# The low half of a weight tile, subtracted on GpSimd in pieces of 512 columns

**Profiler page.** How to read it: one execution, slowest core, us unless ns; L and a number is a source line. 1 busy time by engine, 2 the same in 40 slices (tenths; PEclk the granted TensorE clock), 3 DMA queues, 4 the chain that set the end, 5 groups by cost and what they waited for, 6 DMA issues and landing times.

```text
span 2991.0 us, 44134 instructions
## 1 busy us (share of the span) xinstructions
PE 2855.5 (95%) x18104; PEld 2237.7 (75%) x18104; DVE 1725.8 (58%) x2265; ACT 694.4 (23%) x1185; POOL 1544.7 (52%) x940
## 2 busy tenths in 40 slices
PE   3999998999999999989999989999999999899998
PEld 2766776888877767778888767777777777688786
DVE  5688877666335764464443375675466547472352
ACT  2344311100013442111000124233323333210001
POOL 2424567677755234565666634344434434556663
PEclk8999999999999999999999999999999999999999
DMA  7523543244323111232223211112112212222221
GB/s 258 142 88 127 178 169 136 110 150 147 141 99 91 34 59 64 71 113 85 93 96 106 96 64 54 53 68 66 47 60 67 68 52 67 78 79 97 92 99 57
DMA packets 100031, 285.45 MB, mean 95 GB/s; under 512 B 25998, under 2 KB 33934, under 8 KB 99598
## 3 DMA queue, kind: packets, MB, share of 16 engines
q1 hardware_dynamic: 83232, 274.75, 26.6%
q10 hardware_dynamic: 16622, 8.21, 1.3%
HBM read 280.76 MB, written 6.06 MB: 96 GB/s over the span
## 4 chain that ended last, share of the span: by engine, by line
PE 85%; DVE 10%; issue 2%; ACT 1%; DMA 1%; DVEq 0%; POOL 0%; ACTq 0%; POOLq 0%
PE ps L325 24%; PE ps L327 23%; PE ps L326 22%; PE ps L1206 3%; PE ps L1035 3%; PE ps L1045 2%; PE ps L1055 2%; PE ps L1251 1%; DVE dB L1930 1%; DVE mg L1559 1%; DMA raw<-in_weights_dram 1%; DVE kkB L1938 1%; PE ps L1348 1%; DVE raw L1450 1%; DVE vB L1874 1%
## 5 line engine op out<-in xcount | busy, mean ns | idle before, releaser
L525 POOL CAST wR<-raw 128x1024 fp32r<-128x1024 f32 (+3 forms) x468 | 496.8, 1061 | 1375.2 <-PE ps L327 1269.6
L527 POOL TENSOR_TENSOR wR<-raw,wR 128x1024 fp32r<-128x1024 f32 (+3 forms) x468 | 1053.0, 2250 | 37.5
L325 PE MATMUL ps<-hR,wR 128*128 128x512 f32 x2320 | 945.3, 407 | 58.6 <-DVE hR L1494 54.8
L327 PE MATMUL ps<-hR,wR 128*128 128x512 f32 x2320 | 910.7, 393 | 0.0
L326 PE MATMUL ps<-hR,wR 128*128 128x512 f32 x2320 | 910.7, 393 | 0.0
L325 PEld LDWEIGHTS ps<-hR,wR 128*128 128x128 f32 x2320 | 439.2, 189 | 175.3 <-issue 84.9
L327 PEld LDWEIGHTS ps<-hR,wR 128*128 128x128 f32 x2320 | 438.8, 189 | 94.4
L326 PEld LDWEIGHTS ps<-hR,wR 128*128 128x128 f32 x2320 | 440.1, 190 | 87.3 <-issue 4.8
L1450 DVE CUSTOM_DVE_ANT_0 raw<-raw,cs 128x1024 f32<-128x1024 f32 x96 | 164.5, 1731 | 18.8 <-DMA raw<-in_weights_dram 11.2
L325 PE MATMUL ps<-act_f,wR 128*128 128x512 f32 x352 | 137.9, 392 | 0.0
L327 PE MATMUL ps<-act_f,wR 128*128 128x512 f32 x352 | 137.1, 390 | 0.0
(11 more groups left out here) (358 smaller groups left out, 4125.4 us busy)
## 6 DMA issues: line engine op xcount, KB each, us to landing
raw<-in_weights_dram SPq DMA_DIRECT2D x490, 512.0 KB, 3.3
raw<-in_weights_dram SPq DMA_DIRECT2D x50, 128.0 KB, 2.4
raw<-in_weights_dram SPq DMA_DIRECT2D x16, 256.0 KB, 2.9
bias_copies<-bias_rows ACTq DMA_DIRECT2D x2, 1905.0 KB, 10.0
bias<-bias_copies ACTq DMA_DIRECT2D x16, 224.0 KB, 7.7
xT<-in_x_dram SPq DMA_DIRECT2D x1, 2048.0 KB, 12.1
out_dram<-xT SPq DMA_DIRECT2D x4, 512.0 KB, 2.7
raw<-in_weights_dram SPq DMA_DIRECT2D x4, 192.0 KB, 2.9
```

Of the source, the lines that this page charges most:

```text
L325: mm(out, w_hi, r_hi, start=first, stop=False)
L327: return mm(out, w_lo, r_hi, start=False, stop=last)
L525: nc.gpsimd.tensor_copy(wR[:, u, 0, 0:cols], raw[:, r % RING, 0:cols]).then_inc(hi_done, 1)
L527: nc.gpsimd.tensor_tensor(wR[:, u, 1, 0:cols], raw[:, r % RING, 0:cols], wR[:, u, 0, 0:cols], ALU.subtract).then_inc(tile_ready, 1)
```

**Old kernel.**

| | before |
|---|---|
| device time, median of 3 runs | 2995.93 us (2990.95 to 2996.49) |
| profiled execution, its own time | 2992.76 us |
| its span in the profile | 2991.0 us |
| TensorE matmul, busy | 2855.5 us (95%) |
| VectorE, busy | 1725.8 us (58%) |
| GpSimd, busy | 1544.7 us (52%), 940 instructions |
| ScalarE, busy | 694.4 us (23%) |
| mean granted TensorE clock | 0.985 of full speed |
| the chain that ended last, by engine | PE 85%; DVE 10%; issue 2%; ACT 1%; DMA 1%; DVEq, POOL, ACTq and POOLq 0% each |

**Task.**

```python
D_MODEL, SEQ, DEPTH = 1024, 512, 2
FFN_HIDDEN = -(-8 * D_MODEL // (3 * 256)) * 256        # 2816

# first block, each of 2 layers
    h = rms_norm(x, norm_mix_g) * (1 + sc_m) + sh_m
    proj = h @ w_in
    ...
    merged = (jax.nn.sigmoid(ga) * (o_na @ w_br_na)
              + jax.nn.sigmoid(gb) * (o_mla @ w_br_mla)
              + jax.nn.sigmoid(gc) * (o_gqa @ w_br_gqa))
    x = x + g_m * (merged @ w_out)
    h = rms_norm(x, norm_ffn_g) * (1 + sc_f) + sh_f
    gate, up = jnp.split(h @ ffn_w_gate_up, 2, axis=-1)
    x = x + g_f * ((jax.nn.silu(gate) * up) @ ffn_w_down)

# second block, one layer
        h = rms_norm_2(x, norm1_g[l])
        p = h @ w_in[l]
        ...
        x = x + m @ w_out[l]
        h2 = rms_norm_2(x, norm2_g[l])
        x = x + jnp.square(jax.nn.relu(h2 @ mlp_w1[l])) @ mlp_w2[l]
```

**Change tried.** The subtraction that makes the low half is issued as one instruction per 512 columns (`S` is 512), and the last of them raises `tile_ready`. A tile of 1024 columns gets two instructions in place of one; tiles of 512, 384, 256 or 128 columns keep one.

```diff
@@ -524,8 +524,10 @@
                     pool.wait_ge(tile_used, g - RING + 1)
                 nc.gpsimd.tensor_copy(wR[:, u, 0, 0:cols], raw[:, r % RING, 0:cols]).then_inc(hi_done, 1)
                 pool.wait_ge(hi_done, g + 1)
-                nc.gpsimd.tensor_tensor(wR[:, u, 1, 0:cols], raw[:, r % RING, 0:cols], wR[:, u, 0, 0:cols], ALU.subtract
-                                        ).then_inc(tile_ready, 1)
+                for first in range(0, cols, S):
+                    part = slice(first, min(first + S, cols))
+                    ins = nc.gpsimd.tensor_tensor(wR[:, u, 1, part], raw[:, r % RING, part], wR[:, u, 0, part], ALU.subtract)
+                ins.then_inc(tile_ready, 1)
```

**Effect.** About level: a run takes 0.46% less time than it did.

The kernel with the change took 2979.68 us (median of 5 runs, 2979.21 to 2982.19) against 2994.61 us before (5 runs, 2990.95 to 2996.49). The ratio is 0.9954 with a 95% interval of 0.9943 to 0.9965: 14.9 us faster, a half per cent. The profiled executions have spans of 2977.8 and 2991.0 us, so 13.2 us of it can be looked for in the traces.

What follows compares the result with a forecast made beforehand. The prediction took the kernel to be bound by TensorE where the change acts, with GpSimd's 33 to 113 us of extra work absorbed by its waiting. The sum was 2996 us plus 0 to 1; it predicted 2996 us, range 2989 to 3003.

Steps and rivals of the forecast that it cites:

- Nothing of it lies on the path: At the tile's signal, 0.1 to 0.3 us later but two to three tiles ahead of use: 0 to 1 us counted.
- The picture of a kernel bound by TensorE: Feed-forward window: a 1024-column tile lasts TensorE 5.46 us; GpSimd makes one in 3.63 us and runs ahead.
- the strongest way to the other side: VectorE's 299 us on the chain of waits, 3% longer: end 9 us later, 3005 us; slower by over 0.2%: 0.12.
- The size of the extra work: On GpSimd, one more subtraction instruction for each of 394 tiles: 0.08 to 0.29 us per tile, 33 to 113 us in all.
- It came out of GpSimd's waiting for TensorE: GpSimd's copies waited 1269.6 us for TensorE with the ring of four full; the extra work comes out of that.

**Why the prediction was wrong.**

**What was forecast.** No change: 2996 us, with a range from 2989 to 3003 us, and a chance of 0.04 for faster. Measured were 2979.68 us against 2994.61 us before, a ratio of 0.9954 (0.9943 to 0.9965).

**The main cause.** A GpSimd subtraction reads SBUF, and a VectorE instruction that needs what it holds stands still until it is over. One subtraction of 1024 columns lasts 2.4 us, one of 512 about 1.3 us, so VectorE gets in sooner. In the stages where TensorE waits for VectorE this becomes time: 5.5 us in the first layer's attention stage and 5.3 us in the mix (the third layer up to its MLP, with the recurrence), of 13.2 us between the two profiled executions. In the first attention stage TensorE waited 3.0 us before and 0.8 us after for `mg`, the last result of the merge, and the 3.4 us at a granted clock of 0.50 (1.2 GHz) that followed the longer wait are gone; in all, TensorE's idle time in this stage fell by 3.7 us and its busy time by 1.9 us. In the mix TensorE's idle time fell from 31.8 to 25.9 us. The recurrence's product `kkB` on VectorE takes 0.75 us when GpSimd is not in its way; it took 2738 ns before, 1749 ns with pieces of 512 columns, 1164 ns with pieces of 256, and 752 ns with a GpSimd instruction that only writes. The mix around it took 898.6, 893.3, 886.0 and 878.4 us, and the kernel 2994.6, 2979.7, 2973.8 and 2952.4 us (the last one without the low halves, and helped by a shorter start as well). A short `kkB` alone is not enough: with 64 columns first and 960 behind it took 936 ns, but the next instruction took 2279 ns in place of 693, and the mix took 899.9 us (TensorE's idle time in it was 29.5 us).

**The step that failed** was "Nothing of it lies on the path", with 0 to 1 us counted there: a term for VectorE getting in sooner is missing from the sum, and the kernel became 14.9 us faster. The picture of a kernel bound by TensorE was read from one feed-forward window, where TensorE was busy for 309.44 of 310 us, and taken for all of it; in the mix TensorE stood idle for 31.8 us, 9.6 of them waiting for `kkB`. The prediction followed the change along its semaphores: to the signal `tile_ready`, the tile's use by TensorE, the next transfer. TensorE's wait for GpSimd stayed at 1.0 us, as said. The coupling that carries the gain has no semaphore: it is two engines meeting at the same memory, and no view of waits names it, because the time stands as busy time of VectorE.

**The step beside it** was the strongest way to the other side: VectorE's operations 3% longer because GpSimd is busy for more of the time. It did see VectorE's 10% of the chain running beside GpSimd, but gave it the wrong sign and the wrong measure: it took the harm to grow with GpSimd's busy share. GpSimd's busy time rose by 121 us and VectorE's fell by 129 us. What counts is how long one GpSimd instruction is that VectorE has to stand behind.

**What was right.** The size of the extra work: two pieces take 2.55 us where no VectorE instruction runs beside them, one takes 2.39, so about 0.16 us per tile, or 63 us in 394 tiles; the forecast was 0.08 to 0.29 us. (GpSimd's busy time grew by 121 us, about twice that; in the recurrence its second piece stands behind VectorE and takes 1.75 us in place of 1.3.) It came out of GpSimd's waiting for TensorE, 1269.6 to 1153.4 us, and TensorE's wait for GpSimd stayed at 1.0 us. It also held that a dense stage, feed-forward or MLP, has no use for the change: with the cut in the feed-forward stages and the MLP alone the kernel took 2994.64 us, as before, though VectorE was busy for 80 us less. With the cut everywhere but there it took 2980.25 us.

**What the rows of before would have told.** The same form of instruction, 128x512 with two operands in SBUF, stood in the trace of before with a mean of 739 ns on one line and 2738 ns on another. Here the spread within one form was a wait in disguise; subtracting the short from the long gives 2.0 us per meeting, and the timeline shows whose end it follows. The Trainium skill names the pair that meets on its page "SBUF — State Buffer", section "Who interferes with whom": a VectorE instruction with two SBUF inputs meets a GpSimd instruction that reads SBUF, not one that only writes. By that rule, the trace agrees: beside a GpSimd fill of 1024 columns the instruction took 0.75 us. (One with a single SBUF operand was held up by the fill too, 0.71 us in place of 0.43.)

**What stays open.** A cut of 960 and 64 columns, in either order, still brought 4.7 to 4.9 of the 14.9 us, and its gain in the traces lies in the first attention stage (3.7 and 4.6 us of the 5.5 us that the even cut won there). There a further point of entry is enough to shorten the one long wait for `mg`, from 3.0 us to 0.8 with 960 columns first and 1.1 with 64 first, and with either the clock stayed at 1.00. The second attention stage, with the same program, had a wait for `mg` of only 0.8 us before and 0.2 us after; it gained only 0.7 us from the even cut. Why the two stages met GpSimd so differently before, and whether it is the point of entry itself or the shifted order of the meetings that shortens the wait in the first, wasn't separated. In the mix the length of the pieces decides: TensorE's idle time there was 31.8 us before, 29.5 us with either uneven cut, 25.9 us with halves and 19.1 us with quarters (the mix took 896.3 and 899.9, 893.3 and 886.0 us).

**What to carry to other kernels.**

When two engines can hold each other up at SBUF, look for one instruction form with two very different durations on the engine that is on the path, and count the meetings before declaring the other engine's work free. If the engine with slack holds the other up, shorter instructions on it can pay even though they cost it more: here 63 us of extra GpSimd work that nobody waited for bought 14.9 us. Count only the stages in which the held-up engine is waited for, and expect part of each meeting to come back at the next instruction (here 1.04 of 1.10 us in the place looked at).

**What the runs showed of the hardware.**

- A VectorE instruction with two SBUF operands ended 0.55 us after the GpSimd subtraction it stood behind, with 1024 and with 512 columns alike; its own duration is 0.75 us. One with a single SBUF operand (0.43 us by itself) ended 0.27 to 0.29 us after it.
- The blocking goes both ways, in the order of arrival: the pair of 512 columns took 3.00 us with a VectorE instruction let in between, 2.55 us without.
- One more GpSimd instruction per tile is cheap: undisturbed, 1024 columns took 2.39 us in one piece, 2.55 us in two and 2.82 us in four, 0.14 to 0.16 us for each further piece.
- A GpSimd fill of 1024 columns (0.95 us) did not hold up a VectorE instruction with two SBUF operands (0.75 us), but it did hold up one with a single SBUF operand (0.71 us in place of 0.43).
- In the first attention stage TensorE's granted clock stayed at 1.00 behind waits of 0.8 to 1.1 us and was at 0.50 for 3.4 us behind one of 3.0 us (by estimate 1.7 us of work, half of the 3.4).
- VectorE's busy time is not a measure of its work: the same 2265 instructions took between 1338.9 and 1725.8 us, by what GpSimd did beside them.
